# Ten units of experts instead of eleven, with 96 rows beside 32, in a two-layer diffusion step on one core

## The chip, the cores and the metric

The kernel runs on one core of one Trainium2 chip. The metric is the device time of one execution in microseconds. Before the change it is 1108.21 us, the median of 3 runs (1104.53 to 1113.9).

## The reference

One inference step of a backbone with DEPTH = 2 layers, width 1024, for 128 context tokens and 256 latent tokens (384 in all). Each layer has three groups of heads that read one projection, an output projection, and a grouped mixture of 16 experts. The change is in the mixture:

```
aff = sigmoid(t @ w_router)                      # (384, 16)
sel = (aff + b_router) in 4 groups of 4 experts
g_idx = the group with the largest sum of its two best
e_idx = the two best experts in that group       # top 2 of 4
gates = one_hot(e_idx) * aff / (sum of the two)
hid = silu(t @ w_gate[e]) * (t @ w_up[e])        # 1024 -> 512, per expert
y = sum over experts of (hid * gates) @ w_down[e]  # 512 -> 1024
```

All arrays are float32. Each token goes to two experts, so that a layer has 768 rows for 16 experts, 48 in the mean. Counted from the reference's routing of its own inputs, the two fixed experts (0 and 1) have 31 and 36 rows in layer 0, and the other fourteen, sorted, 90, 82, 68, 64, 58, 49, 48, 43, 42, 38, 35, 32, 31, 21. In layer 1 it is 70 and 65, then 75, 71, 65, 58, 46, 43, 42, 41, 39, 38, 37, 35, 29, 14.

## The kernel before

A layer runs the projections, the heads and the output projection, then the router, then the expert stage. Weights of all of them come through one table of 1 MB slots in memory (`wring`), which SyncE loads in the order of `RING_ORDER` into 14 places in SBUF: 6 of `ring` and 8 of `extra_ring`. The eight extra places lie over buffers of the heads and come free only when those are done (`lent_to_ring`).

**Units.** TensorE holds the tokens as the stationary operand (`hgT`, 128 of the contraction by up to 128 rows) and streams the weights past it, 512 columns at a time. An expert of at most 128 rows takes a unit alone; two experts of at most 64 rows share one, each in its own 64 columns of the array (`UNITS`, L95, and `unit_rows`, L106). Experts 0 and 1 are fixed places. The other fourteen are sorted by how many tokens they have (`sort_crowds`, L2134), and places are dealt out by rank: ranks 0 to 3 get a unit each, ranks 4 to 13 share. SyncE reads the sorted order (`order_i`) to know which expert's weights a place loads (L720 to L723).

**A unit's work.** An indirect DMA on GpSimd gathers the unit's tokens (`gather`, L873); TensorE turns them (`turn_tokens`, L1341); the gate and the up product each read two slots per expert (`gate_or_up`, L1357); ScalarE and VectorE form silu(gate) * up; TensorE turns that (`turn_hidden`, L1369); the down product reads two slots per expert (`down`, L1384). Each of gate, up and down is eight steps for the unit, with one matmul per expert of the unit in a step. The profile counts two records for each float32 matmul. The order on TensorE is a pipeline over units: gate of u+1, turn the hidden rows of u, up of u+1, turn the tokens of u+2, down of u.

**Results.** The rows of the first nine units (`SCATTERED`) are scattered into `y_rows` in memory (L888), read back at the end of the stage as parts (`late` and `y`, L896), scaled by the gates on ScalarE (L1821) and added. ScalarE scales two parts before it copies the last unit's hidden rows (L1785), on which TensorE's last down product waits. The last two units (`LAST`) are added by a matmul with the one-hot matrix instead (L1415).

**Lists.** Which token stands in which row of a unit is worked out on VectorE and TensorE in four lists (`LISTS`, L165): one-hot matrices (L2479), a product with 3 columns (`list_rows`, L1309), and the indices (L2496). List 0 is units 0 and 1, before the first gather; list 1 (units 2 to 5) is multiplied between the gate and the up product of unit 0. GpSimd gathers units 0 and 1 after list 0, loads the second gate (`G`, L881), and then gathers unit 2 after list 1.

**Slots.** `STREAM` (L114) is the order in which the weights are used: four slots of each unit, with the last two of the unit before behind them. They are loaded in that order, and place number j of the stage is `cycle[j % 14]` (`slots_by_turn`, L333): a place is taken up again by the 14th load after. Before each load SyncE waits until the product that read the place has ended (`left`, called in the sync block).

**Overfull experts.** `crowds` (L2167) checks on VectorE whether an expert has more rows than its place gives; if so, a second pass over all 16 experts follows on every engine.

Of the kernel before, what the change touches and what calls it, by code (L numbers as in the profile page):

```python
# [9 lines left out]
ALU = mybir.AluOpType  # L10
# [3 lines left out]
P = 128  # L14
# [9 lines left out]
NE, NG, EPG, TOP_K, FF = 16, 4, 4, 2, 512  # L24
# [36 lines left out]
PER_EXPERT = 6  # L61
# [36 lines left out]
ALONE = [u[0] for u in UNITS if len(u) == 1 and u[0] >= FIXED]  # L98
SHARED = [k for u in UNITS if len(u) > 1 for k in u]

RANK_AT = {k: r for r, k in enumerate(ALONE + SHARED)}
SORTED = NE - FIXED
SHARE = P // 2


def unit_rows(u):  # L106

    return [(k, SHARE * i, SHARE * (i + 1)) if len(UNITS[u]) > 1 else (k, 0, P) for i, k in enumerate(UNITS[u])]


def unit_stream(u, lo, hi):
    return [(k, i) for i in range(lo, hi) for k in UNITS[u]]

# [4 lines left out]
STREAM += unit_stream(NU - 1, 4, 6)  # L118
UNIT_OF = {k: u for u in range(NU) for k in UNITS[u]}

# [3 lines left out]
def ring_order():  # L124

    order = [(n, 2 * k + i) for n, k in FIRST_PAIRS for i in range(2)]
    for n in range(DEPTH):
        for i, js in enumerate(STAGES):
            order += [(n, S_IN + j) for j in js]
            order += [(m, 2 * k + h) for m, k in pairs_after(n, "proj", i) for h in range(2)]  # L130
            if i == S_UP_AFTER:
                order.append((n, S_UP))
        order += [(m, 2 * k + i) for m, k in pairs_after(n, "heads") for i in range(2)]
        order.append((n, S_UP + 1))
        for g in range(len(GROUPS) + 2):
# [7 lines left out]
DVE_STEPS = 164  # L143
VEC = V_TAP + 2 * TAPS
# [19 lines left out]

LISTS = [range(0, 2), range(2, 6), range(6, 9), range(9, NU)]  # L165


LAST = len(LISTS[-1])
SCATTERED = NU - LAST
LAST_PLACES = [k for u in LISTS[-1] for k in UNITS[u]]  # L170

# [161 lines left out]
def slots_by_turn():  # L333

    at, taken, base = [], [0] * (RING + EXTRA), 0
    before = []
    last = [None] * (RING + EXTRA)
    j = 0
    for q, (n, s) in enumerate(RING_ORDER):
        if s < S_EXP:  # L340
            r, base, j = base % RING, base + 1, 0
# [8 lines left out]
        if s >= S_EXP and j == NE * PER_EXPERT:  # L350
            base = cycle[0]
    return at, before
# [13 lines left out]
def build(nc, wring, x_in, vec, rows, ckv_cache, kr_cache, nak_cache, nav_cache, cond, w_router,  # L366
          b_router, rope, shape_consts, na_bias, row_ids, no_token,
          y_prompt, y_sample, new_ckv, new_krope, new_nak, new_nav, h_rows, y_rows, tables, mod_dram):
    with ExitStack() as ctx:
# [583 lines left out]
        def _(pe):  # L953
# [180 lines left out]
            for n in range(DEPTH):  # L1134
# [166 lines left out]
                def list_rows(k):  # L1301
# [4 lines left out]
                    for i, u in enumerate(LISTS[k]):  # L1306
                        for place, lo, hi in unit_rows(u):
                            for t in range(TILES):
                                mm = pe.matmul(b[lo:hi, 3 * i:3 * i + 3], one_hot[:, u % 4, t, lo:hi], row_v[:, t, SEAT[place], :],  # L1309
                                               start=(t == 0), stop=(t == TILES - 1))  # L1310
                    if k == len(LISTS) - 1:
                        for i, u in enumerate(LISTS[k]):
                            for place, lo, hi in unit_rows(u):
# [30 lines left out]
                def gate_or_up(u, what, s, half_done):  # L1344
# [4 lines left out]
                    for i in range(2):  # L1349
# [5 lines left out]
                        for c in range(4):  # L1355
                            for place, lo, hi in unit_rows(u):
                                mm = pe.matmul(b[lo:hi, :], hgT[:, 4 * i + c, lo:hi],  # L1357
# [14 lines left out]
                def down(u, i):  # L1372
# [7 lines left out]
                    for c in range(2):  # L1380
                        for m in range(2):
                            for place, lo, hi in unit_rows(u):
                                at = c * D_MODEL + m * 512
# [488 lines left out]
        def _(dve):  # L1872
# [896 lines left out]
```

## Time and profile before

| | |
|---|---|
| median of 3 runs | 1108.21 us |
| the profiled execution | 1107.25 us, of which the span is 1105.4 us |
| TensorE (PE) busy | 1010.8 us, 91% of the span |
| VectorE, ScalarE, GpSimd busy | 418.2, 289.5, 145.7 us |
| memory read and written | 308.13 MB and 21.25 MB, 298 GB/s over the span |
| expert stage of layer 0 and of layer 1 | first tokens turned at 308.15 and 819.80 us, last down product ended at 568.7 and 1083.0 us |
| mean granted clock of TensorE | 0.952 |

The two expert stages are some 260 us each, nearly half of the span. In the page, PE is TensorE's matmuls, PEld its weight loads, and lines carry the names of the buffers that an instruction writes and reads; 128*64 is a stationary operand of 128 rows by 64 columns. The chain of waits is read from its end: each piece was released by the piece before it. In the table of windows, the DMA share is that of 16 DMA engines.

### The profile page before, as it was taken

The page shows a single profiled execution, that of the slowest core. Times are in us where ns is not written, and L with a number is a line of the kernel's source. Part 1 is how long each engine was busy: PE and PEld are TensorE (multiplying, and loading weights), DVE is VectorE, ACT ScalarE, POOL GpSimd, SP SyncE. Part 2 cuts the span into 40 slices and gives each one's busy share as a digit, 9 for nine tenths or more (in the row PEclk, how much of TensorE's full clock was granted, in tenths as well). Part 3 has the DMA queues.
Part 4 walks back from the last instruction along what each step waited for, and adds up shares of the span by engine and source line. Part 5 has one row for each costly group of instructions (what it writes and reads, how often), then busy time and mean ns, then how long its engine had stood idle before and what let it go on. Part 6 is the DMA issues. An engine that isn't in the chain of part 4 may idle for free.

```text
span 1105.4 us, 12786 instructions
## 1 busy us (share of the span) xinstructions
PE 1010.8 (91%) x4750; PEld 596.2 (54%) x4750; DVE 418.2 (38%) x861; ACT 289.5 (26%) x627; POOL 145.7 (13%) x194
## 2 busy tenths in 40 slices
PE   5899898999689999999979998989959999999965
PEld 1676566578644434434338976778834444343422
DVE  1358644584521111001045788767433110011013
ACT  2334175562111011011135346653201011011120
POOL 2200511010200000100101033202100010001000
PEclk9899999999889999999989999969879999999988
DMA  9768597864877999999961323105778899999961
GB/s 375 315 251 331 167 382 269 318 257 159 362 280 280 422 393 422 421 420 422 419 262 55 138 97 103 50 1 209 277 278 292 342 409 418 420 422 420 422 275 58
DMA packets 51664, 320.94 MB, mean 290 GB/s; under 512 B 8905, under 2 KB 9017, under 8 KB 16656
## 3 DMA queue, kind: packets, MB, share of 16 engines
q1 hardware_dynamic: 38448, 276.59, 62.6%
q0 software_dynamic: 13152, 43.50, 10.5%
q8 instruction: 40, 0.66, 0.2%
q14 instruction: 24, 0.20, 0.0%
HBM read 308.13 MB, written 21.25 MB: 298 GB/s over the span
## 4 chain that ended last, share of the span: by engine, by line
PE 75%; DVE 9%; DMA 9%; ACT 3%; issue 2%; POOL 1%; SPq 0%; POOLq 0%; DVEq 0%; ACTq 0%
PE bank L1357 25%; PE bank L1384 13%; PE bank L977 6%; PE bank L1248 6%; PE bank L995 4%; PE bank L960 4%; DMA late<-y_rows 3%; DMA ring<-wring_dram 3%; PE bank L1107 3%; PE bank L1072 2%; PE bank L1038 2%; PE bank L1341 2%; PE bank L967 2%; DMA hg<-h_rows,h_at 2%; DMA y_rows<-y,y_at 1%
## 5 line engine op out<-in xcount | busy, mean ns | idle before, releaser
L1357 PE MATMUL bank<-ring,hgT 128*64 128x512 f32 (+1 forms) x512 | 160.6, 603 | 2.3 <-DMA ring<-wring_dram 1.7
L1357 PE MATMUL bank<-extra_ring,hgT 128*64 128x512 f32 (+1 forms) x512 | 155.9, 594 | 0.0
L1384 PE MATMUL bank<-extra_ring,hidT 128*64 128x512 f32 (+1 forms) x352 | 110.5, 619 | 16.7 <-ACT hidT L1785 16.7
L2513 DVE TENSOR_TENSOR sg<-bank,sg 128x512 f32<-128x512 f32 x22 | 15.2, 691 | 252.6 <-PE bank L1357 252.6
L1357 PEld LDWEIGHTS bank<-ring,hgT 128*64 128x64 f32 (+1 forms) x512 | 60.2, 160 | 90.8 <-issue 90.8
L1357 PEld LDWEIGHTS bank<-extra_ring,hgT 128*64 128x64 f32 (+1 forms) x512 | 58.3, 157 | 86.6 <-issue 86.5
L1384 PEld LDWEIGHTS bank<-extra_ring,hidT 128*64 128x64 f32 (+1 forms) x352 | 39.9, 162 | 78.0 <-issue 59.7
L2261 DVE SCALAR_TENSOR_TENSOR conv_acc<-conv_in,vecs,conv_acc 128x399 f32<-128x399 f32 x120 | 70.9, 632 | 2.1
L977 PE MATMUL bank<-ring,hT 128*128 128x256 f32 x288 | 66.7, 393 | 2.6 <-DVE hT L1907 2.6
L1107 PE MATMUL bank<-ring,cond_p 128*32 128x512 f32 x384 | 51.8, 656 | 17.8 <-DMA ring<-wring_dram 17.0
L888 POOL DMA_INDIRECT y_rows<-y,y_at x18 | 18.2, 1011 | 368.3 <-DVE y L2522 348.3
L1771 ACT COPY hgT<-bank 128x512 f32<-128x512 f32 x22 | 12.9, 585 | 192.6 <-PE bank L1341 192.6
L760 POOL TENSOR_TENSOR rstd<-ms,half 128x28 f32<-128x28 f32 (+3 forms) x10 | 32.7, 3273 | 231.8 <-DVE ms L1883 231.8
L977 PEld LDWEIGHTS bank<-ring,hT 128*128 128x128 f32 x288 | 56.3, 197 | 11.7 <-DVE hT L1907 2.9
L2522 DVE COPY y<-bank 128x512 f32<-128x512 f32 x18 | 12.4, 691 | 113.4 <-PE bank L1384 113.4
L1779 ACT ACTIVATE sg<-bank 128x512 f32<-128x512 f32 x22 | 13.1, 597 | 158.5 <-PE bank L1357 158.5
L1384 PE MATMUL bank<-ring,hidT 128*64 128x512 f32 (+1 forms) x160 | 49.6, 595 | 0.0
L1341 PE MATMUL bank<-shapes,hg 128*128 128x128 f32 x176 | 25.1, 289 | 24.0 <-DMA hg<-h_rows,h_at 24.0
L1038 PE MATMUL bank<-kT,qT 96*128 96x128 f32 (+3 forms) x144 | 44.5, 444 | 0.2 <-ACT probsT L1632 0.2
L2001 DVE TENSOR_REDUCE rowmax<-bank 128x1 f32<-128x384 f32 (+1 forms) x56 | 24.8, 443 | 50.0 <-PE bank L1038 48.3
L1341 PEld LDWEIGHTS bank<-shapes,hg 128*128 128x128 f32 x176 | 21.2, 148 | 37.2 <-DMA hg<-h_rows,h_at 24.4
L1248 PE MATMUL bank<-out_hi,mixT_hi 128*128 128x512 f32 x96 | 38.7, 403 | 0.7 <-DVE mixT_lo L2329 0.7
(312 smaller groups left out, 1531.3 us busy)
## 6 DMA issues: line engine op xcount, KB each, us to landing
ring<-wring_dram SPq DMA_DIRECT2D x150, 1024.0 KB, 12.5
extra_ring<-wring_dram SPq DMA_DIRECT2D x108, 1024.0 KB, 17.9
y_rows<-hg POOLq DMA_DIRECT2D x6, 1024.0 KB, 7.2
kT<-mod_dram POOLq DMA_DIRECT2D x4, 1024.0 KB, 8.8
late<-y_rows POOLq DMA_DIRECT2D x4, 1024.0 KB, 15.1
ring<-wring_dram SPq DMA_DIRECT2D x4, 832.0 KB, 19.7
h_rows<-h_tok POOLq DMA_DIRECT2D x6, 512.0 KB, 5.4
ring<-wring_dram SPq DMA_DIRECT2D x4, 640.0 KB, 11.5
```

The lines of the kernel that those rows point to most:

```text
L760: pool.tensor_tensor(rstd[:, 0:n], ms[:, 0:n], half[:].broadcast_to([P, n]), ALU.pow) \
L960: mm = pe.transpose(b[0:d, i * P:(i + 1) * P], part, iden[:])
L977: mm = pe.matmul(b[:, 0:n], hT[:, c, t * P:(t + 1) * P], w[:, c, :], start=(c == 0), stop=(c == KC - 1))
L995: mm = pe.matmul(b[:, 0:n], a, w, start=((c, k) == (0, 0)), stop=((c, k) == (KC - 1, 2)))
L1038: mm = pe.matmul(b[:, 0:hi - lo], qT[0:d, s, h, t * P:(t + 1) * P], kT[0:d, s, h, lo:hi], start=True, stop=True)
L1107: mm = pe.matmul(bank[b][32 * i:32 * (i + 1), :], cond_p[:, s % 2 * 4 + i, at:at + 32], w[:, i, :], start=first, stop=last)
L1248: mm = pe.matmul(b[:, :], a, w, start=((c, k) == (0, 0)), stop=((c, k) == (KC - 1, 2)))
L1341: mm = pe.transpose(b[:, i * P:(i + 1) * P], hg[:, u % 2, c * P:(c + 1) * P], iden[:])
L1357: mm = pe.matmul(b[lo:hi, :], hgT[:, 4 * i + c, lo:hi], in_ring(l, expert_slot(place, s + i))[:, c * 512:(c + 1) * 512], start=((i, c) == ...
L1384: mm = pe.matmul(b[m][lo:hi, :], hidT[:, u % 2, 2 * i + c, lo:hi], in_ring(l, expert_slot(place, 4 + i))[:, at:at + 512], start=((i, c) == ...
L2001: dve.tensor_reduce(rowmax[:, t:t + 1], b[:, 0:n], AX, ALU.max).then_inc(sems["dve_step"], 1)
L2261: ins = dve.scalar_tensor_tensor(conv_acc[:, c, :], conv_in[:, c, k:k + C_OUT], tap, conv_acc[:, c, :], ALU.mult, ALU.add)
```

## The change

It alters the table of units and what follows from it.

- **Units.** Ten instead of eleven. Each place has its rows now: 128, 96, 64 or 32. Ranks 0 and 1 get 128 rows, ranks 2 and 3 get 96, ranks 4 to 11 get 64, and ranks 12 and 13 get 32. Units 4 and 7 hold one of 96 beside one of 32. Unit 1 is a pair of 64; the fixed expert 1 is unit 2.
- **Tiles.** A matmul of 96 columns is written as one of 64 and one of 32 (`unit_tiles`), in the list, gate, up and down products.
- **Loads.** Both fixed experts' twelve slots are loaded first (`LOADS`), then the rest in the order of use. A load takes the place whose last reader comes first in that order (`left_at`).
- **Lists.** List 0 is unit 0 alone, list 1 units 1 to 4, list 2 units 5 to 7, list 3 the last two. Eight units are scattered instead of nine.
- **Check.** The rows that a place lacks to 128 are summed in three comparisons and a product, instead of one operation.

```diff
-UNITS = [(0,), (1,), (2, 3), (4,), (5, 6), (7,), (8, 9), (10,), (11, 12), (13,), (14, 15)]
+SHARE = 32
+WHOLE, WIDE, EVEN, SMALL = P, 96, 64, 32
+UNITS = [((0, WHOLE),), ((2, EVEN), (3, EVEN)), ((1, WHOLE),), ((4, EVEN), (5, EVEN)), ((6, WIDE), (7, SMALL)),
+         ((8, WHOLE),), ((9, EVEN), (10, EVEN)), ((11, WIDE), (12, SMALL)), ((13, WHOLE),), ((14, EVEN), (15, EVEN))]
...
+BY_ROWS = sorted(range(FIXED, NE), key=lambda k: -ROWS_AT[k])
+RANK_AT = {k: r for r, k in enumerate(BY_ROWS)}
...
+def unit_tiles(u):
+    out = []
+    for k, lo, hi in unit_rows(u):
+        out += [(k, lo, lo + 64), (k, lo + 64, hi)] if hi - lo == WIDE else [(k, lo, hi)]
+    return out
...
+LOADS = [(k, i) for k in range(FIXED) for i in range(PER_EXPERT)] + [(k, i) for k, i in STREAM if k >= FIXED]
+USED_AT = {ki: a for a, ki in enumerate(STREAM)}
...
-        order += [(n, S_EXP + e * PER_EXPERT + i) for e, i in STREAM]
+        order += [(n, S_EXP + e * PER_EXPERT + i) for e, i in LOADS]
...
-LISTS = [range(0, 2), range(2, 6), range(6, 9), range(9, NU)]
+LISTS = [range(0, 1), range(1, 5), range(5, 8), range(8, NU)]
...
-            if j == 0:
+            if left_at is None:
                 cycle = [(base + i) % RING for i in range(RING)] + [RING + i for i in range(EXTRA)]
-            r, j = cycle[j % len(cycle)], j + 1
+                left_at = {r: i - len(cycle) for i, r in enumerate(cycle)}
+            r = min(left_at, key=left_at.get)
+            left_at[r] = USED_AT[divmod(s - S_EXP, PER_EXPERT)]
...
                         for c in range(4):
-                            for place, lo, hi in unit_rows(u):
+                            for place, lo, hi in unit_tiles(u):
                                 mm = pe.matmul(b[lo:hi, :], hgT[:, 4 * i + c, lo:hi],
                                                in_ring(l, expert_slot(place, s + i))[:, c * 512:(c + 1) * 512],
...
-                dve.tensor_scalar(short[:, FIXED:], rank[:], len(ALONE) - 0.5, float(P - SHARE), ALU.is_gt, ALU.mult) \
-                    .then_inc(sems["dve_step"], 1)
+                enough = [sum(ROWS_AT[k] >= rows_ for k in BY_ROWS) - 0.5 for rows_ in (WHOLE, WIDE, EVEN)]
+                dve.tensor_scalar(short[:, FIXED:], rank[:], enough[0], None, ALU.is_gt).then_inc(sems["dve_step"], 1)
+                dve.wait_ge(sems["dve_step"], step(l))
+                for most in enough[1:]:
+                    dve.scalar_tensor_tensor(short[:, FIXED:], rank[:], most, short[:, FIXED:], ALU.is_gt, ALU.add) \
+                        .then_inc(sems["dve_step"], 1)
+                    dve.wait_ge(sems["dve_step"], step(l))
+                dve.tensor_scalar(short[:, FIXED:], short[:, FIXED:], float(SHARE), None, ALU.mult).then_inc(sems["dve_step"], 1)
```

On TensorE in layer 0, the gate product of unit 4 before, a pair of two experts with 64 rows each; the rows around it are tokens being turned, a down product, hidden rows being turned and the first half of the up product (`hgT` is the turned tokens, `ring` and `extra_ring` the weights):

```order
L1341 MATMUL bank<-shapes,hg 128x128 x8
L1384 MATMUL bank<-extra_ring,hidT 64x512 x16
L1357 MATMUL bank<-ring,hgT 64x512 x16
L1369 MATMUL bank<-shapes,sg 128x128 x4
L1357 MATMUL bank<-ring,hgT 64x512 x8
```

and the gate product of unit 4 now, one expert of 96 rows and one of 32, behind the same kinds of rows:

```order
L1363 MATMUL bank<-shapes,hg 128x128 x8
L1406 MATMUL bank<-extra_ring,hidT 128x512 x8
L1379 MATMUL bank<-ring,hgT 64x512
L1379 MATMUL bank<-ring,hgT 32x512 x2
L1379 MATMUL bank<-ring,hgT 64x512
L1379 MATMUL bank<-ring,hgT 32x512 x2
```

The first number of a shape is the columns of the stationary operand. Sixteen matmuls of one width have become eight of 64 columns, with two of 32 behind each.

GpSimd's queue at the start of the expert stage before; `hg<-h_rows` is a gather, `kT<-mod_dram` the second gate, `y_rows<-y` a scatter:

```order
L873 DMA hg<-h_rows,h_at 128x1024
L881 DMA kT<-mod_dram 128x2048 [waits x_mid]
L873 DMA hg<-h_rows,h_at 128x1024 [waits bank_full6,index_ready]
L873 DMA hg<-h_rows,h_at 128x1024 [waits bank_full6]
L888 DMA y_rows<-y,y_at 768x1024 [waits bank_read4,bank_read3]
```

and now:

```order
L895 DMA hg<-h_rows,h_at 128x1024 [waits index_ready]
L903 DMA kT<-mod_dram 128x2048 [waits x_mid]
L895 DMA hg<-h_rows,h_at 128x1024 [waits bank_full6] x2
L910 DMA y_rows<-y,y_at 768x1024 [waits bank_read4,bank_read3]
```

The first row in each is the gather of unit 1. It waits for list 1 now, and with it the gate's load and the gather of unit 2 behind it.

## Rows read from the trace of the kernel before

**Rows 1.** The page: busy time, memory traffic in 40 slices, weight loads.

```profile
PE 1010.8 (91%) x4750; PEld 596.2 (54%) x4750; DVE 418.2 (38%) x861; ACT 289.5 (26%) x627; POOL 145.7 (13%) x194
...
GB/s 375 315 251 331 167 382 269 318 257 159 362 280 280 422 393 422 421 420 422 419 262 55 138 97 103 50 1 209 277 278 292 342 409 418 420 422 420 422 275 58
...
ring<-wring_dram SPq DMA_DIRECT2D x150, 1024.0 KB, 12.5
extra_ring<-wring_dram SPq DMA_DIRECT2D x108, 1024.0 KB, 17.9
```

**Rows 2.** Chain of waits, layer 0, steady part: start us, us, what.

```profile
507.08 6.87 PE bank L1357 x16
513.95 0.44 PE bank L1369 x4
514.38 6.87 PE bank L1357 x16
521.25 0.87 PE bank L1341 x8
522.13 7.04 PE bank L1384 x32
```

**Rows 3.** Windows: us, busy PE, PEld, DVE, ACT, POOL; PEclk, DMA share, GB/s.

```profile
310.00:326.00 16.00, 16.00 (x50) 7.24 (x50) 2.64 (x9) 1.79 (x2) 1.14 (x1) 0.88 0.56 201
326.00:342.00 16.00, 15.72 (x59) 7.67 (x58) 6.43 (x28) 1.66 (x3) 0.99 (x1) 1.00 0.80 278
342.00:358.00 16.00, 16.00 (x62) 6.54 (x61) 2.08 (x3) 1.33 (x3) 2.05 (x2) 1.00 0.83 301
358.00:530.00 172.00, 172.00 (x664) 71.98 (x664) 18.01 (x35) 18.14 (x32) 13.14 (x13) 1.00 1.01 416
```

**Rows 4.** Timeline of TensorE, the last down product of each layer.

```profile
560.30 8.44 PE L1384 MATMUL bank<-extra_ring,hidT 128*64 128x512 f32 x32 [8.36 <-ACT hidT L1785]
...
1073.35 9.61 PE L1384 MATMUL bank<-extra_ring,hidT 128*64 128x512 f32 x32 [8.30 <-ACT hidT L1785]
```

**Rows 5.** Chain of waits at the end of layer 0's expert stage.

```profile
530.81 7.90 DMA y_rows<-y,y_at
...
540.03 18.57 DMA late<-y_rows
```

**Rows 6.** Timeline of TensorE at four places, by shape: start us, us, instructions.

```profile
394.83 1.03 PE L1384 MATMUL bank<-extra_ring,hidT 128*64 128x512 f32 x4
395.69 1.03 PE L1357 MATMUL bank<-ring,hgT 128*64 128x512 f32 x4
...
349.32 1.45 PE L1384 MATMUL bank<-extra_ring,hidT 128*128 128x512 f32 x3
350.70 1.08 PE L1357 MATMUL bank<-extra_ring,hgT 128*64 128x512 f32 x4
...
356.76 1.03 PE L1357 MATMUL bank<-extra_ring,hgT 128*64 128x512 f32 x4
357.72 0.66 PE L1369 MATMUL bank<-shapes,sg 128*128 128x128 f32 x4
...
51.73 1.04 PE L1107 MATMUL bank<-ring,cond_p 128*32 128x512 f32 x8
52.71 0.70 PE L977 MATMUL bank<-ring,hT 128*128 128x256 f32 x2
```

**Rows 7.** Line 888, the scatters: from issue to landing.

```profile
DMA to landing us min/median/max: 4.0/8.4/9.4
```

**Rows 8.** Tile late, the parts read back: from issue to landing.

```profile
DMA to landing us min/median/max: 12.1/15.1/18.6
```

**Rows 9.** Timeline of GpSimd and of TensorE where unit 1 begins.

```profile
320.99 1.14 POOL L873 DMA_INDIRECT hg<-h_rows,h_at  x1 [18.02 <-DVE h_at L2496]
...
326.55 1.04 PE L1341 MATMUL bank<-shapes,hg 128*128 128x128 f32 x8
```

**Rows 10.** Tile hg, the gathered tokens: from issue to landing.

```profile
DMA to landing us min/median/max: 4.2/9.9/11.5
```

More of the change, by code:

```diff
@@ L88 @@
 UP_WIDTH = 2 * 384 + 512
-UNITS = [(0,), (1,), (2, 3), (4,), (5, 6), (7,), (8, 9), (10,), (11, 12), (13,), (14, 15)]
+SHARE = 32
+WHOLE, WIDE, EVEN, SMALL = P, 96, 64, 32
+UNITS = [((0, WHOLE),), ((2, EVEN), (3, EVEN)), ((1, WHOLE),), ((4, EVEN), (5, EVEN)), ((6, WIDE), (7, SMALL)),
+         ((8, WHOLE),), ((9, EVEN), (10, EVEN)), ((11, WIDE), (12, SMALL)), ((13, WHOLE),), ((14, EVEN), (15, EVEN))]
 NU = len(UNITS)
 FIXED = 2
-ALONE = [u[0] for u in UNITS if len(u) == 1 and u[0] >= FIXED]
-SHARED = [k for u in UNITS if len(u) > 1 for k in u]
-RANK_AT = {k: r for r, k in enumerate(ALONE + SHARED)}
+PLACES = [[k for k, rows_ in u] for u in UNITS]
+ROWS_AT = {k: rows_ for u in UNITS for k, rows_ in u}
+BY_ROWS = sorted(range(FIXED, NE), key=lambda k: -ROWS_AT[k])
+RANK_AT = {k: r for r, k in enumerate(BY_ROWS)}
 SORTED = NE - FIXED
-SHARE = P // 2
 def unit_rows(u):
-    return [(k, SHARE * i, SHARE * (i + 1)) if len(UNITS[u]) > 1 else (k, 0, P) for i, k in enumerate(UNITS[u])]
+    rows_at, out = 0, []
+    for k, n in UNITS[u]:
+        out.append((k, rows_at, rows_at + n))
+        rows_at += n
+    return out
[3 more added lines that the diff above has]
+        out += [(k, lo, lo + 64), (k, lo + 64, hi)] if hi - lo == WIDE else [(k, lo, hi)]
+    return out
 def unit_stream(u, lo, hi):
-    return [(k, i) for i in range(lo, hi) for k in UNITS[u]]
+    return [(k, i) for i in range(lo, hi) for k in PLACES[u]]
 STREAM = unit_stream(0, 0, 4)
@@ L118 @@
 STREAM += unit_stream(NU - 1, 4, 6)
-UNIT_OF = {k: u for u in range(NU) for k in UNITS[u]}
+LOADS = [(k, i) for k in range(FIXED) for i in range(PER_EXPERT)] + [(k, i) for k, i in STREAM if k >= FIXED]
+USED_AT = {ki: a for a, ki in enumerate(STREAM)}
+UNIT_OF = {k: u for u in range(NU) for k in PLACES[u]}
 SEAT = [k if k < FIXED else FIXED + RANK_AT[k] for k in range(NE)]
@@ L142 @@
 V_ADA, V_N1, V_N2, V_DWB, V_LNG, V_LNB, V_QAG, V_TAP = 0, 48, 56, 64, 66, 68, 70, 72
-DVE_STEPS = 164
+DVE_STEPS = 167
 VEC = V_TAP + 2 * TAPS
@@ L161 @@
 GROUPS = [(p, h) for p in range(3) for h in range(4)]
-LISTS = [range(0, 2), range(2, 6), range(6, 9), range(9, NU)]
+LISTS = [range(0, 1), range(1, 5), range(5, 8), range(8, NU)]
 LAST = len(LISTS[-1])
 SCATTERED = NU - LAST
-LAST_PLACES = [k for u in LISTS[-1] for k in UNITS[u]]
+LAST_PLACES = [k for u in LISTS[-1] for k in PLACES[u]]
 PER_LAYER = dict(
@@ L337, in slots_by_turn @@
     last = [None] * (RING + EXTRA)
[L338 removed]
+    left_at = None
     for q, (n, s) in enumerate(RING_ORDER):
         if s < S_EXP:
[L341 removed]
+            r, base, left_at = base % RING, base + 1, None
         else:
[L343 removed]
+            if left_at is None:
                 cycle = [(base + i) % RING for i in range(RING)] + [RING + i for i in range(EXTRA)]
[L345 removed]
+                left_at = {r: i - len(cycle) for i, r in enumerate(cycle)}
+            r = min(left_at, key=left_at.get)
+            left_at[r] = USED_AT[divmod(s - S_EXP, PER_EXPERT)]
         at.append((r, taken[r]))
@@ L349, in slots_by_turn @@
         taken[r] += 1
-        if s >= S_EXP and j == NE * PER_EXPERT:
-            base = cycle[0]
+        if s >= S_EXP and (q + 1 == len(RING_ORDER) or RING_ORDER[q + 1][0] != n):
+            base = min(range(RING), key=left_at.get)
     return at, before
@@ L1312, in list_rows @@
                         for i, u in enumerate(LISTS[k]):
-                            for place, lo, hi in unit_rows(u):
+                            for place, lo, hi in unit_tiles(u):
                                 for t in range(TILES):
@@ L1355, in gate_or_up @@
                         for c in range(4):
-                            for place, lo, hi in unit_rows(u):
+                            for place, lo, hi in unit_tiles(u):
                                 mm = pe.matmul(b[lo:hi, :], hgT[:, 4 * i + c, lo:hi],
@@ L1381, in down @@
                         for m in range(2):
-                            for place, lo, hi in unit_rows(u):
+                            for place, lo, hi in unit_tiles(u):
                                 at = c * D_MODEL + m * 512
```

## The prediction

> **What bounds the kernel now.** Read the page first [rows 1]: TensorE is busy for 1010.8 of 1105.4 us. That share is a mean, so the stage that the change touches has to be read by itself. The chain of waits in order of time [rows 2] shows it: in the steady part of the expert stage the chain never leaves TensorE. One unit is gate 6.87, turning the hidden rows 0.44, up 6.87, turning the next tokens 0.87 and down 7.04 us, together 22.1 us (507.08 to 529.17). A unit of one expert at 128 rows and a unit of two experts at 64 rows cost the same: 6.87 us is eight full-width matmuls, 7.04 us sixteen half-width ones, which run two by two. So a unit less is 22.1 us less of TensorE in each of the two layers.
>
> The table of windows [rows 3] says what would stop that gain. From 358 to 530 us TensorE is busy without a gap and the DMA engines are full as well, at 416 GB/s. A layer's expert weights are 96 loads of 1024 KB (sizes in [rows 1]), 100.7 MB. Eleven units of 22.1 us need them at 414 GB/s, ten at 455. The best slices of the page reach 422 [rows 1]. The two engines are level now, and a stage of ten units would be bound by the weights.
>
> The end of the stage is a third thing. The last unit's down product waits 8.36 us in layer 0 and 8.30 in layer 1 for ScalarE [rows 4], which stands behind the parts read back from memory: a scatter of 7.90 us, then 18.57 us until the second part has landed [rows 5]. TensorE comes back from that pause slower: 8.44 and 9.61 us for what takes 6.87.
>
> **The change part by part.** *Ten units.* Minus 22.1 us of TensorE a layer.
>
> *Two units of 96 and 32 rows.* Each product of such a unit has, for each of its eight steps, one 64-column matmul and two of 32 columns where a pair had two of 64. If matmuls of the two widths ran beside each other as two equal ones do, the section would stay at 7.0 us. No row shows them together, so the cost has to be bounded. What the trace shows is what happens when the width changes [rows 6]. Between half-width and half-width nothing is lost: four records from 394.83 and the next section at 395.69, 0.86 us for two steps of 0.43. From full to half width, three records at 0.43 should end at 350.61, and the next begins at 350.70: 0.09 us lost. From half to full: 356.76 plus 0.86 is 357.62, found 357.72: 0.10. From 32 columns to full: 51.73 plus 0.86 is 52.59, found 52.71: 0.12. So TensorE treats a change of width as something that it must finish the work before it for, and pays about 0.10 us. Those changes all have a full-width matmul on one side, which could not overlap anyway; whether 64 beside 32 is treated the same is the open question. Lower bound: 0 us. Upper bound: nothing overlaps across the change. Then a step is 0.86 us for the 64 columns (two records of 0.43), 0.10 for the change, 0.86 for the two of 32 side by side (the 32-column rows of [rows 6] do run side by side, eight records in two steps of 0.43), and 0.10 back: 1.92 us. Eight steps are 15.4 us for 7.0, so 8.4 more; three sections and two units give 50.4 us a layer. I take this upper value, because the nearest rows, the only ones in which the width changes, all pay for it.
>
> The Trainium skill speaks against this change in the same direction: "TensorEngine Tiling (Array Packing)", section "Tiling Modes", lists 128×64 and 128×32 as different modes and says "Changing tiling mode (not just tile) drains the TensorE". By that rule the upper value holds; that it costs something to switch, the trace agrees with, 0.09 to 0.12 us. Another page of the Trainium skill, "TensorE: Matmul & The Clock Gate", section "Part 3: Packing small matmuls", tells overlap by masks of row and column groups and names no mode; by that the 64 and the 32s would overlap and the extra would be 0. No row of this trace decides between the two.
>
> *The end of the stage.* With these two units TensorE needs 220.6 + 50.4 = 271 us for a layer's units, and the weights 100.7 MB / 416 = 242 us: TensorE is the bound and the DMA queue is no longer full at the end. The read-back chain starts at the end of the down product of the third-last unit, as now. From there TensorE has 22.8 us of its own work (529.17 to 551.94, which is 560.30 less the wait of 8.36), and the chain takes 31.1 (to 560.30). With landings at the quick end of their ranges, 4.0 for the scatter and 12.1 for the parts [rows 7, 8], it is 3.9 and 6.5 shorter, 20.7 us, under TensorE's 22.8. So the pause goes, 8.4 and 8.3 us, and with it the slow product after it, 1.6 and 2.7.
>
> *A pair between the fixed experts, and slots by which is left first.* The pair's rows can only be known after the sort, so the gather for unit 1 moves from list 0 to list 1. The gather that now follows list 1 is issued at 320.99, and TensorE needs unit 1's tokens at 326.55 [rows 9]. Gathers land in 4.2 us at the least and 9.9 in the median [rows 10]; at 321 the DMA engines are half idle [rows 3], so I take 4.2 to 5 and no wait; the other end is 9.9, a wait of 4.4 us a layer. Behind that gather stand, on GpSimd, the load of the second gate (1 MB) and the gather for unit 2, whose tokens are wanted some 15 us later by the sections of [rows 2]. The pair's last gate weights go into slots that its own first ones leave, some 5 us before they are wanted; at most 1 us of waiting. Where TensorE is the bound, earlier weights bring nothing; below nothing I exclude, for there is no wait for weights in the middle of the stage to remove.
>
> *Small edits.* One one-hot less before list 0 (0.5 us earlier, as two take 1.03 us there); three more VectorE operations of some 0.2 us in the check for overfull experts, beside TensorE's products, where VectorE is busy 18 of 172 us [rows 3]; a few more 3-column matmuls in the lists. Together 0.
>
> **The sum.** Layer 0: -22.1 + 50.4 - 8.4 - 1.6 = +18.3 us. Layer 1: -22.1 + 50.4 - 8.3 - 2.7 = +17.3. Together +35.6. The profiled execution took 1107.25 us for its span of 1105.4; that gives 1142.9. The median of the runs, 1108.21, is 1.0 above, so I forecast 1143.5 us. This case alone reaches from 1125 (no 0.10 at a change) to 1170: where the two records of a matmul are dealt out in turn, there are four changes a step and 10 us more a section, and if the pause stays that is 16 us more.
>
> **Rivals.** *The widths overlap (not slower).* The section of 96 and 32 stays at 7.0 us and DMA becomes the bound. Then only idle DMA time can be won. Between 310 and 358 us that is 16 x (0.44 + 0.20 + 0.17) = 13 us [rows 3]. The first 7 of it belong to unit 0, whose slots are released as before; of the remaining 6, a pair in place of a single unit, releasing twelve slots instead of six, may fill 3 to 4. The last product, which then waits for its own weights rather than for the parts, gives 2 to 3 more. That is -6 a layer, 1096 us, from 1088 to 1106 by how much of the 13 us is filled and whether the gather of unit 1 comes late. For it: half-width matmuls at different columns run fully side by side. Against: the 0.10 at every change of width. *TensorE alone is the bound and widths overlap:* -44 us, 1064. Against it speak 416 GB/s and a full queue over 172 us. *The overlap is partial*: the widths run together but a step pays the 0.10 of a change once or twice, 0.8 to 1.6 us a section, 5 to 10 us a layer. TensorE's 226 to 231 us are then still under the weights' 242: 1098 to 1110. *The checks send tokens to a second pass.* The kernel repeats all 16 experts if an expert has more rows than its place. By the reference's routing the third and fourth largest have 68 and 64 tokens in layer 0, 65 and 58 in layer 1, all under 96; the two smallest 31 and 21, 29 and 14, under 32 by a single token in layer 0. If it happened, 16 experts one after the other at 22 us each would add over 350 us.
>
> **How the numbers follow.** About 1% is what a measurement of this kernel can tell from no change, 1097 and 1119 us. Serial widths 0.58, nearly all slower. Overlapping widths 0.31: 0.18 faster by over 1%, 0.13 within. Partial overlap 0.07: 0.05 within, 0.02 slower. TensorE alone 0.03: faster. Second pass 0.01: slower. Faster 0.21, same 0.18, slower 0.61. The range takes in both sides, 1090 to 1168; the likeliest case has 1125 to 1170.
>
> **What would show it.** If I am right, the gate, up and down sections of units 4 and 7 take about 15 us each with the 64-column and the 32-column records starting in turn, TensorE stays full, the DMA share falls under 0.95 in the middle of the stage, and the waits of 8.4 us are gone. If the sections take 7 us with three starts within 0.02 us, the step on the widths is wrong and the rest of the sum with it; then waits of TensorE for weights should stand in the second half of the stage. A wait for the gather before unit 1's tokens would show that I took its landing too short.

## The result, and the profile after

The changed kernel took 1151.17 us, the median of 4 runs (1149.52 to 1161.2); the kernel before, beside it, 1108.56 us (1104.53 to 1113.9). The ratio is 1.04, with a 95% interval of 1.0326 to 1.0474: slower, as forecast, and 7.7 us above the forecast of 1143.5. The profiled execution took 1149.52 us, its span is 1147.7, against 1105.4 before: +42.3 us, where the sum gave +35.6.

The page of the changed kernel, the lines that answer to [rows 1]:

```profile
PE 1068.2 (93%) x4930; PEld 571.6 (50%) x4930; DVE 414.0 (36%) x861; ACT 285.4 (25%) x619; POOL 141.6 (12%) x190
...
GB/s 376 319 259 282 207 371 298 319 201 228 272 361 383 379 401 365 331 402 323 287 303 53 130 101 94 48 55 147 389 233 414 348 423 344 330 409 319 351 264 55
```

TensorE is busy 57 us longer, and in the expert stages (slices 12 to 20 and 31 to 39) the traffic no longer stands near 420 GB/s but moves between 264 and 423: the loads wait for TensorE.

The chain of waits, layer 0, from the end of unit 3's down product to the middle of unit 5, and the last units (start us, us, what):

```profile
398.53 15.88 PE bank L1379 x48
414.41 0.59 PE bank L1391 x4
415.00 15.88 PE bank L1379 x48
430.88 1.02 PE bank L1363 x8
431.90 7.02 PE bank L1406 x32
438.92 7.06 PE bank L1379 x16
445.98 0.44 PE bank L1391 x4
446.42 6.87 PE bank L1379 x16
453.29 0.87 PE bank L1363 x8
454.16 15.88 PE bank L1406 x48
...
578.69 3.63 PE bank L1406 x8
...
583.09 10.51 PE bank L1406 x40
```

Gate, up and down of unit 4 (48 records each) take 15.88 us, beside 7.0 for those of a pair of 64 and 6.87 for those of a single unit, as in [rows 2]; those of unit 7 take 15.88 us as well. The x40 of the last row is half of the product before and the whole of the last one, in one piece: the pause of [rows 4] is gone.

The gate product of unit 4 by shape (line, engine, buffers, shape, records | busy us, mean ns), 398.6 to 414.3 us:

```profile
L1379 PE MATMUL bank<-ring,hgT 128*64 128x512 f32 x16 | 8.6, 618 | 0.0
L1379 PE MATMUL bank<-ring,hgT 128*32 128x512 f32 x32 | 8.4, 605 | 0.0
```

The two busy times add up to 17.0 us, 1.1 more than the 15.88 of the section, and that 1.1 is only the tail of each record, whose end is modelled: a record of 592 ns follows another of its width after some 0.43 us. Single records say it directly. A step begins with the 64 columns at 400.447 and 400.927, then the 32s start in pairs, at 401.449 and 401.456 and again at 401.903 and 401.909, and the next 64 at 402.432. A step is 1.985 us: 0.48 and 0.52 for the two records of the 64, 0.45 and 0.53 for the two pairs of 32. Two matmuls of one width run side by side; the 64 and the 32 do not.

Windows of the changed kernel, as in [rows 3] (start:end, length in us, busy PE, PEld, DVE, ACT, POOL; PEclk, DMA share, GB/s):

```profile
310.00:326.00 16.00, 16.00 (x55) 6.93 (x54) 2.34 (x9) 1.32 (x2) 2.74 (x3) 0.88 0.52 196
326.00:342.00 16.00, 13.57 (x82) 6.09 (x82) 6.44 (x28) 1.76 (x3) 0.99 (x1) 1.00 1.00 390
342.00:358.00 16.00, 16.00 (x52) 7.24 (x49) 2.07 (x3) 1.17 (x2) 2.05 (x2) 1.00 1.01 421
358.00:530.00 172.00, 172.00 (x628) 52.22 (x628) 13.70 (x31) 13.25 (x23) 10.12 (x10) 1.00 0.91 363
```

The loads do start earlier, 390 and 421 GB/s where 278 and 301 stood, and then have to wait for TensorE to leave slots: 363 instead of 416 GB/s in the long middle, where TensorE is busy for 172.00 of 172 us and the DMA share is 0.91.

The timeline of TensorE in unit 1 (start us, us, instructions, idle time and what ended it) has the one new wait:

```profile
326.45 1.04 PE L1363 MATMUL bank<-shapes,hg 128*128 128x128 f32 x8
...
336.32 3.65 PE L1379 MATMUL bank<-ring,hgT 128*64 128x512 f32 x16 [0.37 <-DMA ring<-wring_dram]
341.75 3.65 PE L1379 MATMUL bank<-extra_ring,hgT 128*64 128x512 f32 x16 [1.78 <-DMA extra_ring<-wring_dram]
```

The gathered tokens of unit 1 are not waited for (no bracket on the first row); the pair's last up weights are, 0.37 and 1.78, together 2.2 us (2.2 in layer 1 too).

Where the 42.3 us stand: layer 0's stage, from the first tokens turned (307.69) to the end of the last down product (593.60), is 285.9 us instead of 260.6, +25.3. Layer 1's (840.34 to 1126.12) is 285.8 instead of 263.2, +22.6. Between the stages it is 246.74 instead of 251.06 us, -4.3; before the first stage -0.5; after the last -0.9. These five add up to +42.2, the rest is rounding.

The stretch between the stages holds the same work in both kernels. A window over just that stretch, of before (568.74 to 819.80 us) and of after (593.60 to 840.34), columns as in [rows 3]:

```profile
568.74:819.80 251.06, 226.90 (x1207) 186.48 (x1207) 172.54 (x343) 109.47 (x250) 47.21 (x53) 0.92 0.35 131
```

```profile
593.60:840.34 246.74, 222.58 (x1205) 181.75 (x1205) 171.91 (x344) 109.36 (x250) 45.58 (x51) 0.94 0.36 137
```

TensorE is busy 4.3 us less there for as many matmuls, at a mean granted clock of 0.94 instead of 0.92, and the stretch is 4.3 us shorter.

### The profile page after: what moved, and what is told of

Same layout as the page of the kernel before. It is cut to its first block, busy times and chain, and to the rows that moved or that the text cites. A ratio compares the mean times of both kernels' runs of the same rounds, so it can differ in the third digit from the quotient of the medians.

```text
span 1147.7 us, 13110 instructions
## 1 busy us (share of the span) xinstructions
PE 1068.2 (93%) x4930; PEld 571.6 (50%) x4930; DVE 414.0 (36%) x861; ACT 285.4 (25%) x619; POOL 141.6 (12%) x190
## 4 chain that ended last, share of the span: by engine, by line
PE 78%; DVE 9%; DMA 6%; ACT 3%; issue 2%; POOL 1%; SPq 0%; DVEq 0%; POOLq 0%; ACTq 0%
PE bank L1379 30%; PE bank L1406 15%; PE bank L999 6%; PE bank L1270 5%; PE bank L1017 4%; PE bank L982 3%; DMA ring<-wring_dram 3%; PE bank L1129 3%; PE bank L1060 2%; PE bank L1094 2%; PE bank L1363 2%; DMA extra_ring<-wring_dram 2%; DMA hg<-h_rows,h_at 1%; PE bank L989 1%; PE bank L1306 1%
## 5 line engine op out<-in xcount | busy, mean ns | idle before, releaser
L1379 PE MATMUL bank<-ring,hgT 128*64 128x512 f32 (+2 forms) x560 | 191.3, 609 | 0.4 <-DMA ring<-wring_dram 0.4
L1379 PE MATMUL bank<-extra_ring,hgT 128*64 128x512 f32 (+2 forms) x592 | 169.5, 599 | 4.5 <-DMA extra_ring<-wring_dram 4.0
L2541 DVE TENSOR_TENSOR sg<-bank,sg 128x512 f32<-128x512 f32 x20 | 13.8, 692 | 300.9 <-PE bank L1379 300.9
L1379 PEld LDWEIGHTS bank<-ring,hgT 128*64 128x64 f32 (+2 forms) x560 | 56.4, 146 | 124.6 <-issue 124.5
L1379 PEld LDWEIGHTS bank<-extra_ring,hgT 128*64 128x64 f32 (+2 forms) x592 | 51.0, 140 | 113.0 <-issue 113.0
L1406 PE MATMUL bank<-ring,hidT 128*64 128x512 f32 (+2 forms) x288 | 96.2, 600 | 0.0
L1406 PE MATMUL bank<-extra_ring,hidT 128*64 128x512 f32 (+2 forms) x288 | 81.8, 600 | 0.0
L1406 PEld LDWEIGHTS bank<-ring,hidT 128*64 128x64 f32 (+2 forms) x288 | 29.7, 148 | 58.7 <-issue 58.7
L1406 PEld LDWEIGHTS bank<-extra_ring,hidT 128*64 128x64 f32 (+2 forms) x288 | 22.2, 136 | 53.4 <-issue 52.6
L1815 ACT COPY y<-bank 128x512 f32<-128x512 f32 x16 | 9.4, 586 | 127.0 <-PE bank L1406 127.0
## 6 DMA issues: line engine op xcount, KB each, us to landing
extra_ring<-wring_dram SPq DMA_DIRECT2D x100, 1024.0 KB, 10.5
```

The source lines that it names most:

```text
L1379: mm = pe.matmul(b[lo:hi, :], hgT[:, 4 * i + c, lo:hi], in_ring(l, expert_slot(place, s + i))[:, c * 512:(c + 1) * 512], start=((i, c) == ...
L1406: mm = pe.matmul(b[m][lo:hi, :], hidT[:, u % 2, 2 * i + c, lo:hi], in_ring(l, expert_slot(place, 4 + i))[:, at:at + 512], start=((i, c) == ...
```

## The experiments

Theory A: a change of matmul width lets nothing overlap, every 64 and 32 in a step run one after the other, and that price (8.9 us a section) outweighs a unit less. Theory B: what costs is the third matmul of a step, however wide. A third candidate was the new order of loads, slots and lists.

Beside the result the kernel before took 1108.56 us; beside the runs below it took between 1113.67 and 1113.77. So two kernels are compared by their ratios to the kernel before, or by the length of their expert stages in the traces, and not by their medians alone.

**Three matmuls of 32 in place of 64 and 32** (four32).

```diff
-        out += [(k, lo, lo + 64), (k, lo + 64, hi)] if hi - lo == WIDE else [(k, lo, hi)]
+        out += [(k, lo + 32 * j, lo + 32 * j + 32) for j in range(3)] if hi - lo == WIDE else [(k, lo, hi)]
```

> The changed kernel with the 96 rows written as three matmuls of 32 columns in place of 64 and 32, so that a step of units 4 and 7 is four matmuls of one width. Theory A (a change of width lets nothing overlap): the sections of these units fall from 15.88 to 7.0 us, TensorE's stage to some 221 us, and the weights bind instead; with at most 6 us of idle DMA time to fill a layer, 1096 us (1088 to 1106). Theory B (a third matmul in a step does not fit beside two others, whatever its width): four a step are no faster than three, sections of 15.9 us or more and 1151 us or more.

1088.95 us (1086.06 to 1097.84, 6 runs) beside 1113.67 before; ratio 0.9787 (0.9751 to 0.9823). It computes the same as the changed kernel with more matmuls, and is faster than the changed kernel and than the kernel before. The chain of waits, unit 4:

```profile
402.91 7.00 PE bank L1379 x64
409.91 0.59 PE bank L1391 x4
410.50 7.00 PE bank L1379 x64
```

Sixty-four records in 7.00 us where 48 took 15.88. Theory B falls: a step has four matmuls and not three, and costs less than half. TensorE's waits by line, over the span (line, released by: us, times, longest), of the expert stage's products, and the middle of the stage:

```profile
...
PE bank L1379 <- DMA extra_ring<-wring_dram: 14.3, 11, 2.6
PE bank L1406 <- ACT hidT L1807: 8.8, 2, 4.9
PE bank L1379 <- DMA ring<-wring_dram: 8.5, 5, 2.3
```

```profile
358.00:530.00 172.00, 165.09 (x862) 64.04 (x862) 16.88 (x36) 16.03 (x28) 14.17 (x14) 0.99 1.00 406
```

TensorE is no longer full and waits for weights in small pieces, while the DMA share is 1.00. The bound has moved to the weights, as the rival of overlapping widths had it.

**The same matmuls, grouped by width** (grouped_widths): in each half product all 64-column matmuls first, then the 32-column ones.

```diff
-                        for c in range(4):
-                            for place, lo, hi in unit_tiles(u):
+                        for tiles in by_width(u):
+                            for c in range(4):
+                                for place, lo, hi in tiles:
```

> The changed kernel with the same matmuls in units 4 and 7, but in each half product all 64-column ones first and then all 32-column ones: two changes of width a half instead of eight. Theory A: the 64 columns still run alone and the 32s in twos, but 12 of 16 changes a section go, at 0.10 us each: sections of 14.3 to 14.7 us, 6 sections x 2 layers x 1.2 to 1.6 us less, 1132 to 1137 us. Theory B, or a cost by the number of matmuls: 15.9 us and 1151 us as they are the same matmuls. If the change of width is the whole cost (the widths overlap otherwise), sections fall towards 8 us and the time towards 1100.

1138.17 us (1132.21 to 1142.3, 4 runs), ratio 1.0221 (1.0166 to 1.0276). The chain of waits, unit 4's gate product:

```profile
399.17 14.27 PE bank L1385 x48
```

1.61 us less than 15.88, with 4 changes of width in a section instead of 16: 0.13 us for a change. Six sections a layer make 9.7 us, and the two stages are 274.6 and 275.3 us, 11.3 and 10.5 shorter than in the changed kernel. Of that, the stretch between the stages takes 8.7 back in this execution (584.57 to 840.05 us), at a lower granted clock for the same work:

```profile
584.57:840.05 255.48, 233.15 (x1205) 189.56 (x1205) 172.14 (x344) 109.36 (x250) 45.59 (x51) 0.90 0.36 133
```

The ratios agree with the stages: 1.04 and 1.0221 are 20 us apart, where the medians, taken beside a kernel before that was 5 us apart, show only 13. Grouped or not, the 64s take eight steps and the 32s eight more, 16 x 0.86 = 13.8 us.

The run prices the change; its time says little about the overlap. Grouped, the four 64-column matmuls of a half stand in one piece ahead of the 32s, all in the same columns, 0.86 us each, and in this trace the records start in the order of the program. So even widths that overlap could do so only where two pieces meet, and my expectation that the section would then fall towards 8 us left that out. What bears on the overlap is such a place: the first two 32s start at 402.673 and 402.679, 0.52 us after the last record of the 64s (402.150), and not beside it.

**Eleven units as before, with the new loads, slots and lists** (eleven_new_order).

```diff
-UNITS = [((0, WHOLE),), ((2, EVEN), (3, EVEN)), ((1, WHOLE),), ((4, EVEN), (5, EVEN)), ((6, WIDE), (7, SMALL)),
-         ((8, WHOLE),), ((9, EVEN), (10, EVEN)), ((11, WIDE), (12, SMALL)), ((13, WHOLE),), ((14, EVEN), (15, EVEN))]
+UNITS = [((0, WHOLE),), ((2, EVEN), (3, EVEN)), ((1, WHOLE),), ((4, WHOLE),), ((5, EVEN), (6, EVEN)), ((7, WHOLE),),
+         ((8, EVEN), (9, EVEN)), ((10, WHOLE),), ((11, EVEN), (12, EVEN)), ((13, WHOLE),), ((14, EVEN), (15, EVEN))]
...
-LISTS = [range(0, 1), range(1, 5), range(5, 8), range(8, NU)]
+LISTS = [range(0, 1), range(1, 5), range(5, 9), range(9, NU)]
```

> Eleven units of 128 and 64 rows as before, with the new order alone: a pair as unit 1, both fixed experts loaded first, slots by which is left first. TensorE binds, so theory A and the forecast expect no gain in the stage but up to 2 us of waits for the pair's last up weights (2.1 us in the changed kernel) against a queue that runs ahead: 1104 to 1112 us. A rival that puts part of the 42 us on the new order expects it clearly slower, 1115 us or more.

1111.1 us (1104.4 to 1119.22, 12 runs), ratio 1.0005 (0.9972 to 1.0038): nothing. So the loss is not the order's. By the traces layer 0's stage is 3.2 us longer than in the kernel before, and layer 1's 2.3 us shorter. But the order brings nothing either, although it fills the queue early (407 and 415 GB/s in the windows from 326 and from 342 us, where [rows 3] has 278 and 301). The chain at the end of layer 0 shows why:

```profile
531.49 8.29 DMA y_rows<-y,y_at
...
541.10 18.90 DMA late<-y_rows
...
561.70 9.32 PE bank L1406 x32
```

The last down product still waits for the parts read back, as in [rows 5]. The last of the runs below come back to this.

**Three 32s, in the kernel before's order of units and loads** (four32_old_order).

```diff
-UNITS = [((0, WHOLE),), ((2, EVEN), (3, EVEN)), ((1, WHOLE),), ((4, EVEN), (5, EVEN)), ((6, WIDE), (7, SMALL)),
+UNITS = [((0, WHOLE),), ((1, WHOLE),), ((2, EVEN), (3, EVEN)), ((4, EVEN), (5, EVEN)), ((6, WIDE), (7, SMALL)),
...
-LOADS = [(k, i) for k in range(FIXED) for i in range(PER_EXPERT)] + [(k, i) for k, i in STREAM if k >= FIXED]
+LOADS = STREAM
...
-LISTS = [range(0, 1), range(1, 5), range(5, 8), range(8, NU)]
+LISTS = [range(0, 2), range(2, 6), range(6, 8), range(8, NU)]
```

> As four32, but with the units' and loads' order of the kernel before: both fixed experts first, loads in the order of use, lists of units 0 to 1, 2 to 5, 6 to 7 and 8 to 9. If the pair between the fixed experts fills idle DMA time as I think (3 to 4 us a layer), this is 4 to 8 us slower than four32, near 1102 us. If the new order only moves waits about, both are the same within 3 us. By theory B both stay at 1151 or more.

1099.46 us (1091.28 to 1104.64, 6 runs), ratio 0.9861 (0.9818 to 0.9904), on the same chip as four32 at 0.9787. The intervals overlap at their ends (0.9818 and 0.9823); the medians are 10.5 us apart. The windows of the two show the early loads that the new order adds, and what follows:

```profile
326.00:342.00 16.00, 15.71 (x63) 7.57 (x62) 6.43 (x28) 1.66 (x3) 0.99 (x1) 1.00 0.86 294
342.00:358.00 16.00, 16.00 (x57) 6.74 (x57) 2.08 (x3) 1.17 (x2) 2.05 (x2) 1.00 0.82 281
358.00:530.00 172.00, 159.43 (x874) 60.61 (x872) 16.47 (x35) 16.15 (x28) 12.13 (x12) 1.00 1.01 420
```

```profile
326.00:342.00 16.00, 15.52 (x88) 6.55 (x86) 6.45 (x28) 1.76 (x3) 1.24 (x2) 1.00 1.00 382
342.00:358.00 16.00, 13.57 (x42) 6.00 (x43) 1.67 (x3) 1.17 (x2) 0.00 (x0) 0.89 0.97 387
```

First this run, then four32, whose row from 358 us stands above. By the shares four32 is ahead by 16 x (0.14 + 0.15) = 4.6 us of loads at 358 us. In layer 0 hardly anything of it arrives: from 358 to 530 us this run moves 420 GB/s and four32 406, the last weights land 251.2 and 250.8 us after the stage's start, and the stages are 255.0 and 254.6 us. In layer 1 they are 258.4 and 253.4, 5.0 us apart. The two stages together give 5.4 us of the 10.5; the rest lies outside of them. That the new order is worth something where the weights are the bound is likely, then, but its size is not shown, nor is why the later loads are slower in four32.

**Three 32s in unit 4 alone** (unit4_three32).

```diff
-        out += [(k, lo, lo + 64), (k, lo + 64, hi)] if hi - lo == WIDE else [(k, lo, hi)]
+        if hi - lo == WIDE:
+            out += [(k, lo + 32 * j, lo + 32 * j + 32) for j in range(3)] if u == 4 else [(k, lo, lo + 64), (k, lo + 64, hi)]
+        else:
+            out += [(k, lo, hi)]
```

> The changed kernel with the 96-row place of unit 4 alone written as three matmuls of 32 columns; unit 7 keeps 64 and 32. Theory A (each section pays by itself that nothing overlaps across a change of width, 15.88 us where four matmuls of 32 take 7.00): unit 4's three sections take 7.0 us each, unit 7's stay at 15.9, which takes 3 x 8.88 = 26.6 us of TensorE a layer. TensorE then needs about 286 - 27 = 259 us a layer, while the weights at the 406 GB/s of the four32 run need 248, so most of it stays a gain: 25 to 53 us less than the changed kernel in all, 1098 to 1126 us, with TensorE waiting for weights behind unit 4 for a few us. A rival (what four32 gained came from unit 7, where it frees the end of the stage, and unit 4 is hidden behind weights): no more than 10 us less, 1140 us or above.

1100.0 us (1096.95 to 1101.5, 4 runs) beside 1113.77 before; ratio 0.9876 (0.9847 to 0.9905). The chain of waits:

```profile
400.18 7.00 PE bank L1382 x64
...
468.37 15.88 PE bank L1382 x48
```

Unit 4's sections are 7.00, unit 7's still 15.88. The stages are 258.4 and 257.2 us, 27.5 and 28.6 shorter than in the changed kernel, where three sections of 8.88 are 26.6. The stretch between the stages is the same (246.9 and 246.7 us, both at a granted clock of 0.94); before the first stage this execution was 3.3 us longer, so that the span fell by 52.6, from 1147.7 to 1095.1. The price is paid by each section by itself, and none of it is hidden. The other half of the same saving, unit 7's, brings only some 10 us more (ratio 0.9787 in four32; 7.7 us in the two stages): there the weights take over.

**The pause at the end alone** (before_hidden_first): the kernel before, where ScalarE copies the last unit's hidden rows ahead of the two parts.

```diff
+                evac_hidden(NU - 1)
                 act.wait_ge(extra_known, n + 1)
...
                 scale_part(0)
                 scale_part(1)
-                evac_hidden(NU - 1)
```

> The kernel before with the same move alone: ScalarE copies the last unit's hidden rows before it scales the parts read back. It prices the pause of 8.36 and 8.30 us that the prediction took away with the change. Theory A (the pause is ended by that copy alone, and the parts are wanted only by the additions behind the product, of which the first could start at about 561 us in place of 568.7): 7 to 10 us less in each layer, 14 to 20 in all, some 1092 us, ratio 0.982 to 0.987. A rival (the additions wait for the parts as the product did): 0 to 4 us less, ratio over 0.995.

1105.98 us (1098.11 to 1112.21, 10 runs) beside 1113.77; ratio 0.9917 (0.9886 to 0.9949), 8 to 9 us instead of the 14 to 20 that theory A of this run expected. The timeline of TensorE, layer 0:

```profile
560.88 3.65 PE L1384 MATMUL bank<-extra_ring,hidT 128*64 128x512 f32 x16 [1.92 <-DMA extra_ring<-wring_dram]
568.56 6.20 PE L1384 MATMUL bank<-extra_ring,hidT 128*64 128x512 f32 x16 [4.03 <-DMA extra_ring<-wring_dram]
```

The product no longer waits for the copy, and waits 1.92 + 4.03 = 5.95 us for its own weights instead (1.24 + 3.87 in layer 1). In layer 0 the slow product stays too: its second half takes 6.20 us where 3.65 is usual. The profiled execution, 1112.21 us, is the longest of the ten, so its stages are compared and not its span: they are 1.0 and 6.9 us shorter than in the kernel before, 7.9 of the 21.0 us that the pauses and the slow products had been. Both expectations missed: the pause of 8.4 us had a second wait of 5 to 6 us behind it, hidden by the first.

**The same move with the new order** (eleven_new_order_hidden_first): eleven_new_order with the diff just shown.

> Eleven units of 128 and 64 rows with the changed kernel's loads, slots and lists (as eleven_new_order), and with the last unit's hidden rows copied before the parts are scaled. The two alone measured 1.0005 and 0.992; in before_hidden_first the last product, freed of its wait for the copy, waited 5.95 and 5.11 us for its own weights. Theory A (the new order fills the DMA engines between 326 and 358 us, share 1.01 where before has 0.80 and 0.83, which is 16 x (0.21 + 0.18) = 6.2 us of loads, and so covers just that wait): the last product waits under 2 us, 6 to 9 us less a layer, 12 to 18 in all, ratio 0.984 to 0.989, more than the two apart. Theory B (the lead is used up by the time the stage ends, since slots come free only as TensorE leaves them): the last product waits 4 us or more for weights again, ratio 0.990 to 0.994.

1100.03 us (1092.5 to 1105.19, 6 runs) beside 1113.73; ratio 0.9892 (0.9843 to 0.9941). The time is at the edge between the two expectations and decides little, the timeline of TensorE decides:

```profile
559.10 3.65 PE L1406 MATMUL bank<-ring,hidT 128*64 128x512 f32 x16 [0.60 <-DMA ring<-wring_dram]
566.14 1.12 PE L1427 MATMUL bank<-late,shapes 128*128 128x512 f32 x2 [3.39 <-DVE y_split L2569]
```

The wait for weights is 0.60 us (1.23 in layer 1) instead of 5.95 and 5.11, as theory A had it. A third wait has come up behind it: the first addition waits 3.39 us (0.81 in layer 1) for VectorE. VectorE has to scale the second part first, behind ScalarE, which waits for that part to land and starts on it only at 562.81 us. The stages are 3.5 and 8.7 us shorter than in the kernel before. Layer 1 is within the 6 to 9 that theory A expected, and layer 0 short of it by about that wait of 3.39 us.

**The move on top of four32** (four32_hidden_first): four32 with the same diff.

> four32, with ScalarE copying the last unit's hidden rows before it scales the two parts read back. In four32 the last down product of the two layers waits 3.9 and 4.9 us for that copy. Theory A (in layer 0 the product's own weights land last, 562.05 us there, so that the wait for the copy is covered; in layer 1 the wait for the parts is real and its product runs 1.7 us slower behind it): 0 in layer 0, 3 to 6 us in layer 1; some 1085 us, ratio to the kernel before 0.972 to 0.977. A rival (the additions behind the product need the same parts, so the end does not move): as four32, 0.979.

1092.14 us (1083.85 to 1099.19, 6 runs), ratio 0.9792 (0.9751 to 0.9833), where four32 had 0.9787: no gain. The stages are 1.1 and 0.4 us shorter than in four32. The timeline, layer 1:

```profile
1058.71 3.65 PE L1406 MATMUL bank<-extra_ring,hidT 128*64 128x512 f32 x16 [3.42 <-DMA extra_ring<-wring_dram]
1065.34 3.65 PE L1406 MATMUL bank<-ring,hidT 128*64 128x512 f32 x16 [2.97 <-DMA ring<-wring_dram]
```

The 3 to 6 us that I expected in layer 1 are not there. I had read layer 1's pause as a wait for the parts alone; its weights land as late as layer 0's, and the last 3.65 us of the product cannot start before them either way.

## Why the prediction was right

**What bounds the kernel.** Right. The two engines were level: with TensorE relieved by 53 us in unit 4 all of it came back (56 us in the stages), with another 53 in unit 7 only 8 to 10.

**A unit less, -22.1 us a layer.** It is in the sum as forecast; no run took it alone. The stages close with it: in layer 0, -22.1 + 53.3 (six sections) - 8.4 - 1.6 + 2.2 (weights in unit 1) is +23.4, found +25.3; in layer 1 -22.1 + 53.3 - 8.3 - 2.7 + 2.2 is +22.4, found +22.6. Two things are not in these sums. The kernel before itself waited for weights, 0.2 us in layer 0 and 1.5 in layer 1 (just before the pause), and the changed kernel doesn't: so 2.1 and 1.7 us are left to place. And the sections beside one of two widths are a little longer: from unit 4's gate product to unit 9's it is 165.5 us in each layer (398.53 to 564.07 in layer 0), where five units before take 110.9 (373.80 to 484.72) and six sections add 53.3. That is 1.3 us. The rest, 0.8 and 0.4 us, I can't place.

**The widths.** This was the step that decided, and the upper bound was the right end to take: 64 and 32 columns don't overlap. Shown three ways, by the starts of the records, by four32 and by unit4_three32. Its size was a little short: a section is 15.88 us and not 15.4, so 8.9 more instead of 8.4, 2.9 us a layer. A step has 1.985 us instead of 1.92: the change costs 0.13 (grouped_widths) where I had read 0.10 from [rows 6]. The Trainium skill's rule ("TensorEngine Tiling (Array Packing)", section "Tiling Modes", a change of mode drains TensorE) stood against the change, and the trace agrees: the two widths take turns, 1.985 us a step. The prediction's other reading, by masks alone, by which the extra would be 0, doesn't hold between widths.

**The end of the stage.** The pause went, as forecast, but narrowly, and by terms that missed in both directions. From the end of unit 7's down product (564.07) to the hidden rows copied (585.85) the chain took 21.8 us in layer 0, where the prediction had 20.7; TensorE's product began at 586.51, 0.7 us later, and 1.5 us later in layer 1. The scatter took 8.7 us in the median from issue to landing, where I had taken 4.0, and the parts 5.4 to 8.2, where I had taken 12.1. That the two errors cancelled was luck. My account of what the pause is was incomplete as well. I had the read-back chain against TensorE's own work and left the weights out; before_hidden_first shows them 5 to 6 us late there too. In the changed kernel, whose TensorE is slower, they are in time; with the same loads and a fast TensorE (four32_hidden_first) they are late by 3.42 and 2.97 us. In a kernel that had removed the pause and nothing else, the same terms, 21.0 us in two layers, would have been wrong by more than half: the stages gave 7.9.

**Gather and slots.** No wait for unit 1's tokens, as chosen. The wait for the pair's last weights is 2.2 us a layer, where I had at most 1 and nothing in the sum: this term was mis-sized.

**Small edits.** Nothing seen in the stages that could be told from the above. The -5.7 us outside of the stages (4.3 between them, 0.5 before, 0.9 after) were not in the sum. The 4.3 are the granted clock, 0.92 before and 0.94 after in the same work. I had counted a slow clock only for the product right behind the pause [rows 4]; in before the stretch between the stages begins behind that pause, in after behind a TensorE that never stopped. The missing pause alone doesn't explain it: grouped_widths has none either, and the same work ran at 0.90. What sets the clock of that stretch stays open.

**The sum.** The 6.7 us between +35.6 and +42.3: twelve sections at 0.48 more, +5.8; the weights of unit 1, which had no term in the sum, +4.4; outside of the stages -5.7; the waits of the kernel before that went with the change, -1.7; the sections beside two widths, +2.6; unexplained in the stages +1.2. The errors partly cancelled, so the total is nearer than its terms. The upper end of the likeliest case was added wrongly: four changes a step at 0.10 us are 1.6 us more a section and 10 a layer, so 19 in two, and not "10 us more a section". With the pause kept that is 1179 us and not 1170. The result lies inside either way.

**The rivals.** Overlapping widths had 0.31, and four32 shows what it would have given. The mechanism was right (weights as the bound) and the price too small: 1096 from 1107.25 is 1.0%, measured 2.1%. In the stages four32 is 6.0 and 9.7 us shorter than the kernel before, 15.8 in all, where the rival had 12. Its term for the early idle DMA time was 3 to 4 us a layer; four32_old_order puts it at 0.4 and 5.0. The rest of the 2.1% lies outside of the stages and stays open; the runs of four32 had a mean granted clock of 0.951 in the median, those of the kernel before beside them 0.942. The prediction also never saw that the same rows could be written in one width, which was the way to have that rival.

## What to carry to other kernels

Pack matmuls beside each other only in one column width: 96 rows beside 32 are four tiles of 32, at more instructions and less than half the time. Where a place has two things that end nearly together (here the parts, the weights and TensorE's own work), taking away the wait that the trace names gives the distance to the next one and not its length; look for the landing of everything that is used there. An order of loads that fills an idle queue early can pay only if the weights are what is waited for at the end, and even there it gave 0.4 us in one layer and 5.0 in the other.

## What the runs showed of the hardware

Four matmuls of 32 columns start within 0.02 us (403.293, 403.300, 403.307 and 403.313 in four32) and the next four 0.43 us later, so a step of four is as fast as one of 128 columns: 7.00 us for eight steps beside 6.87. A 64-column record directly after a change of width is followed after 0.48 us and not 0.43, and the last one before a change after 0.52; I had expected one charge at the change, and it is spread over both records (of a section of the changed kernel, 400.447 to 402.432).

The stretch between the two stages, the same work in these kernels, took 246.7, 251.1 and 255.5 us at a mean granted clock of 0.94, 0.92 and 0.90 (the changed kernel, before, grouped_widths): some 4.4 us for each 0.02. In a kernel of this kind single executions have to be compared stage by stage, at the clock of each.
